# A fused decoder layer on one core: another order of work in the first expert block

**Profiler page.** One profiled execution on the slowest core, in us unless ns is written; L12 is line 12 of the kernel. 1 busy time (PEld: TensorE's weight loads), 2 busy tenths in 40 slices (PEclk: granted clock), 3 DMA queues, 4 the chain that ended last, 5 costly groups with the idle time before them and its releaser, 6 DMA issues.

```text
span 1581.6 us, 20708 instructions
## 1 busy us (share of the span) xinstructions
PE 1523.4 (96%) x7131; PEld 1068.0 (68%) x7131; DVE 1269.5 (80%) x1066; ACT 1002.0 (63%) x918; POOL 189.1 (12%) x132
## 2 busy tenths in 40 slices
PE   5999899997999999999999999999999999999997
PEld 3887655654666667666666676666666676666666
DVE  4323244458999999999999999999999999999973
ACT  5323323425677777777777777777777777777642
POOL 4000000004211111111111111111111111112000
PEclk9999799888999999999999999999999999999999
DMA  4134500244999999999999999999999999999921
GB/s 166 53 107 169 191 14 14 67 154 156 364 368 376 379 380 382 381 381 376 372 372 372 384 375 385 381 374 380 370 368 380 383 381 378 382 378 374 373 109 53
DMA packets 127393, 466.59 MB, mean 295 GB/s; under 512 B 8979, under 2 KB 9542, under 8 KB 127366
## 3 DMA queue, kind: packets, MB, share of 16 engines
q1 hardware_dynamic: 119510, 438.80, 73.3%
q0 software_dynamic: 7280, 25.33, 6.5%
q10 hardware_dynamic: 576, 2.10, 0.3%
HBM read 446.67 MB, written 19.53 MB: 295 GB/s over the span
## 4 chain that ended last, share of the span: by engine, by line
PE 92%; DVE 4%; issue 2%; ACT 1%; DMA 1%; POOL 0%; SPq 0%; POOLq 0%; ACTq 0%; DVEq 0%
PE ps L1183 44%; PE ps L1215 22%; PE ps L987 9%; PE ps L1003 4%; PE ps L1302 2%; PE ps L1065 1%; PE ps L1171 1%; PE ps L1222 1%; PE ps L1198 1%; PE ps L1055 1%; PE ps L941 1%; PE ps L1027 1%; PE ps L1088 1%; PE ps L1086 0%; PE ps L1078 0%
## 5 line engine op out<-in xcount | busy, mean ns | idle before, releaser
L1480 DVE TENSOR_TENSOR HL<-W,HL 128x2048 fp32r<-128x2048 f32 x384 | 869.6, 2284 | 55.1 <-ACT HL L771 51.2
L771 ACT ACTIVATE HL<-W 128x2048 fp32r<-128x2048 f32 x382 | 731.8, 1917 | 183.8 <-PE ps L1183 107.9
L1183 PE MATMUL ps<-HL,XTh 128*96 128x512 f32 x2048 | 565.9, 398 | 3.6 <-DVE HL L1480 3.6
L1183 PEld LDWEIGHTS ps<-HL,XTh 128*96 128x96 f32 x2048 | 324.8, 162 | 136.6 <-DVE HL L1480 4.4
L1183 PE MATMUL ps<-HL,XTl 128*96 128x512 f32 x1024 | 320.7, 395 | 0.0
L1215 PE MATMUL ps<-HL,HIDTh 128*96 128x512 f32 x1024 | 280.9, 396 | 1.7 <-DVE HIDTl L1508 1.3
L1215 PEld LDWEIGHTS ps<-HL,HIDTh 128*96 128x96 f32 x1024 | 162.7, 161 | 81.8 <-issue 13.6
L1183 PEld LDWEIGHTS ps<-HL,XTl 128*96 128x96 f32 x1024 | 165.9, 162 | 70.9
L599 POOL DMA_INDIRECT y_sums<-actT,row_of x31 | 57.1, 1842 | 951.0 <-ACT actT L825 951.0
L1215 PE MATMUL ps<-HL,HIDTl 128*96 128x512 f32 x512 | 159.6, 393 | 0.0
L1215 PEld LDWEIGHTS ps<-HL,HIDTl 128*96 128x96 f32 x512 | 82.7, 161 | 35.3
(11 more groups left out here) (271 smaller groups left out, 1385.6 us busy)
## 6 DMA issues: line engine op xcount, KB each, us to landing
W<-in_w_dram SPq DMA_DIRECT2D x384, 1024.0 KB, 8.2
wst<-in_w_in_dram SPq DMA_DIRECT2D x6, 2048.0 KB, 8.0
H<-in_x_dram SPq DMA_DIRECT2D x8, 512.0 KB, 6.3
wst<-in_w_out_dram SPq DMA_DIRECT2D x2, 2048.0 KB, 10.7
W<-in_w_ple_gate_dram SPq DMA_DIRECT2D x4, 1024.0 KB, 7.8
y_sums<-M SPq DMA_DIRECT2D x1, 2688.0 KB, 15.6
f_rows<-M ACTq DMA_DIRECT2D x4, 512.0 KB, 2.7
out_dram<-TL SPq DMA_DIRECT2D x4, 512.0 KB, 2.6
```

The costliest lines, as they stand in the source:

```text
L771: act.activation(HL[:, k % HRING, 0], w_slot(k), ACT.Copy).then_inc(w_hi, 1)
L1183: last = pe.matmul(ps[0:CAP, 2 * h + n], xt[:, c], HL[:, s, part, cc * 1024 + n * 512:cc * 1024 + (n + 1) * 512], start=(h == 0 and c == 0 ...
L1480: dve.tensor_tensor(HL[:, k % HRING, 1], w_slot(k if ready is None else k - 4), HL[:, k % HRING, 0].bitcast(F32), ALU.subtract).then_inc(w ...
```

**Old kernel.**

| | before |
|---|---|
| time, median of 3 runs | 1580.39 us (1580.03 to 1584.59) |
| profiled execution: its time, its span | 1583.35 us, 1581.6 us |
| PE busy (TensorE) | 1523.4 us, 96% |
| DVE busy (VectorE) | 1269.5 us, 80% |
| ACT busy (ScalarE) | 1002.0 us, 63% |
| POOL busy (GpSimd) | 189.1 us, 12% |
| chain that ended last: PE, DVE | 92%, 4% |
| PE busy, 370 to 380 us, granted clock | 7.69 us, 0.83 |
| PE busy, 380 to 390 us, granted clock | 6.15 us, 0.96 |
| PE busy, 390 to 400 us, granted clock | 6.16 us, 0.53 |
| PE busy, 410 to 445.4 us, granted clock | 35.40 us, 1.00 |

**Computes.**

```python
f = rms_norm(h, g_ffn)
# expert e, for the rows of its tokens:
hid = xb @ w1[e] + b1[e]                       # 1024 -> 2048
y   = clamped_swiglu(hid) @ w2[e] + b2[e]      # 1024 -> 1024
h = h + (sum over a token's 4 experts of gate * y)
ple = rms_norm(p @ w_ple_proj, g_ple)          # embedding, 256 -> 1024
h = h + sigmoid(h @ w_ple_gate) * ple
out = rms_norm(h, g_final)
```

**Patch.** It changes the order of the first block on TensorE, ScalarE and VectorE, puts a part of the token products between earlier steps, loads ScalarE's sigmoid table earlier by a small activation, scales the embedding in 16 pieces behind blocks 2 to 17, and exchanges some steps at the end. The norm weights `gffn` get another place and a later load.

```diff
+FIRST = [0, 1, 2, 3, 8, 9, 6, 7, 10, 11]
+GPARTS = 4
-                return k + 1 if k < 4 else k - 1
+                return FIRST.index(k) + 1
-                return {6: 3, 7: 4, 8: 1, 9: 2, 10: 5, 11: 6}[k]
+                return chunks(b, {6: 2, 7: 3, 8: 0, 9: 1, 10: 6, 11: 7}[k])
# GpSimd
-            for t in range(NT):
-                pool.tensor_tensor(pleo[:, t], pleo[:, t], gple, ALU.mult).then_inc(ple_scaled, 1)
+            def scale_ple(i):
+                t, w = i // GPARTS, D // GPARTS
+                n = slice((i % GPARTS) * w, (i % GPARTS + 1) * w)
+                ...
+                pool.tensor_tensor(pleo[:, t, n], pleo[:, t, n], gple[:, n], ALU.mult).then_inc(ple_scaled, 1)
             for b in range(NE - 1):
                 ...
                 add_block(b)
+                if 2 <= b < 2 + GPARTS * NT:
+                    scale_ple(b - 2)
# ScalarE
+            act.activation(gcol[:], tok[0:CAP, 0:1], ACT.Sigmoid).then_inc(gcol_ready, 1)
+            act.wait_ge(bias_in, 64)
+            act.activation(BB[:, 0:512], b1raw, ACT.Copy).then_inc(bb_hi, 1)
+            split_x(0)
             ple_square(0)
-            split_x(0)
+            choose_bias(0)
             ple_scale(0)
-            choose_bias(0)
             ple_square(1)
+            split_hi(0, 8)
             ple_scale(1)
-            act.wait_ge(bias_in, 64)
-            act.activation(BB[:, 0:512], b1raw, ACT.Copy).then_inc(bb_hi, 1)
             ple_square(2)
+            split_hi(0, 9)
             ple_scale(2)
             split_hi(0, 6)
+            split_hi(0, 7)
             ple_square(3)
+            sigmoid(0, 0)
             ple_scale(3)
-            split_hi(0, 7)
             (slot_gate and GT copied out)
+            move_out(0, 0)
-            sigmoid(0, 0)
-            for k in range(8, 11):
-                split_hi(0, k)
-            move_out(0, 0)
+            split_hi(0, 10)
             split_hi(0, 11)
# TensorE
+            slot_tokens(0, 3)
             turn_h(T3, 1)
+            slot_tokens(3, 5)
             router(T3)
-            (both halves of prow turned)
+            slot_tokens(5, 11)
             (ranks)
-            for a in range(A):
-                ...
-                last = pe.matmul(ps[0:CAP, 0, 0:NE], ohJ[:, a, :], oh_tok[:, a, :], start=(a == 0), stop=(a == A - 1))
+            slot_tokens(11, A3)
+            turn_ple(0)
+            pe.wait_ge(oh_ready, 2)
+            slot_tokens(A3, A)
+            turn_ple(1)
+            def first_expert():
+                w1_chunk(0, 0)
+                ple_tile(2)
+                w1_chunk(0, 1)
+                w1_chunk(0, 2)
+                turn_x(1)
+                w1_chunk(0, 3)
+                ple_tile(3)
+                pe.wait_ge(pp_out, NT - 1)
+                add_b1(0)
+                w1_chunk(0, 8)
+                gate_tables()
+                w1_chunk(0, 9)
+                turn_hidden(0, 0)
+                w1_chunk(0, 6)
+                w1_chunk(0, 7)
+                w2_chunk(0, 0, 0, 10, chunks(0, 10))
+                w2_chunk(0, 0, 1, 11, chunks(0, 11))
# VectorE
             split_lo(0, 0)
+            split_lo(0, 1)
             token_rows(0, T3)
             ...
-            split_lo(0, 1)
+            split_lo(0, 2)
             ...
-            split_lo(0, 2)
-            rest_x(0)
             split_lo(0, 3)
             (BB)
+            rest_x(0)
             (tables, first part)
+            split_lo(0, 8)
             (tables, second part)
-            split_lo(0, 6)
+            split_lo(0, 9)
             (Gd, own, pair)
+            split_lo(0, 6)
             clamp(0, 0)
+            swiglu(0, 0)
             split_lo(0, 7)
+            rest_hidden(0, 0)
             (row_of of the extra blocks)
-            swiglu(0, 0)
-            for k in range(8, 11):
-                split_lo(0, k)
-            rest_hidden(0, 0)
+            split_lo(0, 10)
             split_lo(0, 11)
# VectorE, tail
             gate_lo(1)
+            add_last(0)
             add_sums(1)
-            add_last(0)
+            rest_h2(0)
             gate_lo(2)
-            rest_h2(0)
             gate_lo(3)
```

More of the change, by code:

```diff
@@ L94, in hybrid_layer @@
         ktail = in_w(14336, 2, SEQ)
-        gffn = W[:, 18432:19456]
+        gffn = W[:, 22528:23552]
         H = sb("H", [P, NT, D])
@@ L413, in load_expert @@
             for k in range(NK):
-                sp.wait_ge(w_lo, b * NK + (k - 7))
+                sp.wait_ge(w_lo, chunks(0, k + 6) if first_block(b - 1) and k < 2 else b * NK + (k - 7))
                 load_chunk(sp, b, k, before_e if k in (4, 5) else e)
@@ L451, in _ @@
                     sp.wait_ge(proj, NGRP)
-                    sp.dma_start(gffn, g_ffn[0].partition_broadcast(P)).then_inc(gffn_in, 16)
                     for t in range(NT):
                         sp.dma_start(H[:, t], x[0, t * P:(t + 1) * P, :]).then_inc(x_back, 16)
+                    sp.wait_ge(rg_ready, NT)
+                    sp.dma_start(gffn, g_ffn[0].partition_broadcast(P)).then_inc(gffn_in, 16)
                 sp.dma_start(wst[:, n], wo_v[:, :, n * 512:(n + 1) * 512]).then_inc(wst_in[n], 16)
@@ L493, in _ @@
             sp.wait_ge(piece_used, (n + (NE - 1)) * NK + 8)
-            sp.wait_ge(ple_scaled, NT)
+            sp.wait_ge(ple_scaled, GPARTS * NT)
             for t in range(NT):
@@ L606, in add_block @@
                 add_rows(row_of[:, b:b + 1])
-            pool.wait_ge(gple_in, 16)
-            pool.wait_ge(pp_out, NT)
-            for t in range(NT):
-                pool.tensor_tensor(pleo[:, t], pleo[:, t], gple, ALU.mult).then_inc(ple_scaled, 1)
+            def scale_ple(i):
+                t, w = i // GPARTS, D // GPARTS
+                n = slice((i % GPARTS) * w, (i % GPARTS + 1) * w)
+                if i == 0:
+                    pool.wait_ge(gple_in, 16)
+                    pool.wait_ge(pp_out, NT)
+                pool.tensor_tensor(pleo[:, t, n], pleo[:, t, n], gple[:, n], ALU.mult).then_inc(ple_scaled, 1)
             for b in range(NE - 1):
@@ L817, in store_y @@
             def store_y(b, used, second=False):
+                act.wait_ge(gcol_ready, b + 1)
                 act.activation(gcol[:], slot_gate[:, bass.ds(b, 1)], ACT.Copy).then_inc(gcol_ready, 1)
                 act.wait_ge(piece_used, used)
-                act.wait_ge(gcol_ready, b + 1)
+                act.wait_ge(gcol_ready, b + 2)
                 if not second:
@@ L1118, in _, with slot_tokens, turn_ple @@
                 mix_out(T3, 1, c)
[L1119 to L1123, removed]
+            def slot_tokens(a0, a1):
+                for a in range(a0, a1):
+                    last = pe.matmul(ps[0:CAP, 0, 0:NE], ohJ[:, a, :], oh_tok[:, a, :], start=(a == 0), stop=(a == A - 1))
+                if a1 == A:
+                    last.then_inc(tok_done, 1)
+            def turn_ple(c):
                 for t in range(NT):
@@ L1126, in _ @@
                 last.then_inc(pt2_done, 1)
+            pe.wait_ge(oh_ready, 1)
+            pe.wait_ge(ft_out, 2 * T3 + 1)
+            slot_tokens(0, 3)
+            turn_h(T3, 1)
+            slot_tokens(3, 5)
+            router(T3)
+            slot_tokens(5, 11)
             pe.wait_ge(mk_ready, 2)
@@ L1133, in _ @@
             pe.matmul(ps[:, 7, T3 * NE:NT * NE], ones[:], PX[:, NT], start=True, stop=True).then_inc(rank_done, 1)
-            pe.wait_ge(oh_ready, 1)
-            for a in range(A):
-                if a == A3:
-                    pe.wait_ge(oh_ready, 2)
-                last = pe.matmul(ps[0:CAP, 0, 0:NE], ohJ[:, a, :], oh_tok[:, a, :], start=(a == 0), stop=(a == A - 1))
-            last.then_inc(tok_done, 1)
+            slot_tokens(11, A3)
+            pe.wait_ge(ple_ld, 32)
+            turn_ple(0)
+            pe.wait_ge(oh_ready, 2)
+            slot_tokens(A3, A)
+            turn_ple(1)
             def ple_tile(t):
@@ L1184, in w1_chunk @@
                                              start=(h == 0 and c == 0 and xt is XTh and part == 0),
-                                             stop=(h == 1 and c == NC - 1 and xt is XTl))
+                                             stop=(h == 1 and k == (7 if first_block(b) else 9) and cc == 1 and xt is XTl))
                 last.then_inc(piece_used, 1)
@@ L1223, in turn_hidden, with expert_block @@
                 last.then_inc(th_done, 1)
-            def expert_block(b, first=False):
+            def expert_block(b):
                 w1_chunk(b, 0)
-                if first:
-                    ple_tile(2)
                 w1_chunk(b, 1)
-                if not first:
-                    turn_hidden(b - 1, 1)
+                turn_hidden(b - 1, 1)
                 w1_chunk(b, 2)
@@ L1234, in expert_block @@
                 w1_chunk(b, 3)
-                if first:
-                    ple_tile(3)
-                    pe.wait_ge(pp_out, NT - 1)
                 add_b1(b)
-                if not first:
```

(20 more changed lines are left out.)

**Predicted.** TensorE was taken to set the end. First block 8 us, token products 1 and tail 1, less 0.5 for the pieces, gave 9.5 us, 1571 us; with a little more idle going, 1570 us, range 1564 to 1576 us.

**After the run.** About level: a run takes 0.45% less time than it did.

The kernel after takes 1575.42 us (median of 8 runs, 1572.12 to 1578.20), the kernel before 1581.20 us on the same chips (8 runs, 1578.59 to 1586.32). The ratio is 0.9955, 95% interval 0.9944 to 0.9966: faster by 0.45%, 5.4 to 8.9 us, about 7.1 us at the ratio itself (5.8 us between the two medians). The forecast was 1570 us, range 1564 to 1576 us. The profiled execution of after took 1578.20 us, with a span of 1576.4 us.

The account below looks back on a forecast made before the run.

Parts of the forecast that it names:

- The token products: Ahead of the first row transposes: 5.13 us of products go mostly into gaps, embedding's first tile limits the gain to about 1 us.
- both sides of the first block's sum: First block on TensorE: 8.7 us of waits and 2.4 us of slow clock removed, two waits of 1.5 us each added.
- the extra idle that was allowed on top: A little more idle than counted was expected to go, taking the forecast from 1571 to 1570 us.
- All of PE's gain reaches the end: Later expert blocks end where TensorE ends, with no wait left, so time gained in the first block reaches the end whole.
- The first block, 8 us net: First expert block on TensorE: 11.1 us of waits and slow clock can go, two waits are added, net about 8 us.
- The two waits that were foreseen: First block: gate tables wait for the last embedding rows, chunks 10, 11 for ring slots of 6, 7; 1.5 us each.
- The tail, 1 us: End of the kernel: one addition of 1.14 us leaves the chain, 1 us gained.
- The pieces, 0.5 us charged: Blocks with scaling: 16 GpSimd pieces of about 0.6 us each stretch VectorE, mostly in slack; 0.5 us lost.
- the way to a slower kernel: In 16 blocks each piece delays VectorE beyond its own length; TensorE pays 0.9 us each, 14.4 us, about 1585 us; slower 0.04.

**Why the prediction was right, and which of its steps missed.**

The forecast was 1570 us, between 1564 and 1576 us, and faster with a chance of 0.9. The time came out at 1575.42 us, ratio 0.9955 (0.9944 to 0.9966), near the slow edge of the range. The direction and the main mechanism held. The token products were forecast as 1 us gained and came out as 0.9 us lost, both sides of the first block's sum were too small, and the extra idle that was allowed on top did not come: between the router's logits and the end the traces come out 7.6 us shorter, where the sum had 9.5 us.

**The main cause.** In the old order TensorE stood still for 6.39 us in the first expert block because VectorE ran late while GpSimd scaled the embedding (382.13 to 391.94 us). VectorE's two products for the first hidden half took 2.90 and 2.72 us, where they take 0.69 us in after, and two short operations ahead of them took 1.29 and 2.32 us, where they take 0.23 and 0.18 us. The timeline of before, VectorE:

```profile
383.25 1.29 DVE L1598 TENSOR_SCALAR none<-slot_gate,tok 96x21 f32<-96x21 f32 x1 [1.25 <-ACT slot_gate L862]
384.58 2.32 DVE L1599 SCALAR_TENSOR_TENSOR row_of<-slot_gate,none 96x21 int32<-96x21 f32 x1
386.82 2.90 DVE L1499 SCALAR_TENSOR_TENSOR T<-T 96x512 f32<-96x512 f32 x1
389.76 2.72 DVE L1504 TENSOR_TENSOR HIDr<-T,SIG 96x512 f32<-96x512 f32 x1
```

The change removes this wait twice over. With the scaling alone moved into pieces the kernel took 1578.49 us, ratio 0.9969 to before, and the wait was 0.29 us. With the new order but the scaling back in one stretch it took 1576.47 us, ratio 0.9953: the hidden half is then ready 3.7 us before the scaling starts. Both together gave 0.9955: in the traces from the logits to the end the three kernels lie within 0.5 us of each other (1238.9, 1238.6 and 1238.4 us), so the gains do not add. The prediction laid the wait to GpSimd, which the kernel with only the scaling moved bears out; that the order by itself would cure it too, it did not say.

The Trainium skill says in "SBUF — State Buffer", section "Who interferes with whom", that a VectorE instruction with two SBUF inputs contends with a GpSimd instruction that reads SBUF, and that the port pair which the two engines share is an exclusive lock. The traces agree: GpSimd's four products take about 2.4 us each, the two stretched VectorE products run about as long as one of them, and with the scaling back in the new order a VectorE subtraction with one input in PSUM kept its 0.56 us in the midst of it.

**All of PE's gain reaches the end.** Right. From the second block to the last hidden transposes before took 1098.80 us and after 1098.89 us, and the five other kernels that were traced lie within 0.1 us of that.

**The first block, 8 us net.** 7.4 us behind the bias product, by the traces: 35.35 us became 27.99 us. That the net came so close is in part luck, for the two sides of the sum were both too small. Removed were not 11.1 but 14.1 us: the waits of 2.31, 6.39 and 1.30 us, and slow clock of 1.7 us on chunk 6 (4.47 us, where half of a pair at full clock is 2.77 us) and 2.4 us on the next pair. The two rows of before that the forecast left out, from the timeline and the chain:

```profile
394.74 2.02 PE L1183 MATMUL ps<-HL,XTh 128*96 128x512 f32 x4 [1.30 <-DVE HL L1480]
...
375.77 4.47 PE ps L1183 x12
```

Added were not 3 but 6.8 us. The two waits that were foreseen came, 1.98 us for the embedding's last rows and 1.63 us for chunk 10's split; two things were not foreseen: the gate tables behind the first wait ran partly at the low clock (granted 0.63; 4.51 us, where before had 2.70 us in the chain), and the second block waited 1.38 us for its rows. With the gate tables put behind chunk 9 that wait and its slow clock vanish and the stretch is 24.21 us, so the place of the tables cost 3.8 us in this trace. It need not cost all of it each time: with the load of chunk 8 held back and the tables in the same place, the wait was 1.98 us again, but the tables took 2.91 us and the stretch 26.38 us.

**The token products, 1 us gained.** This step missed: the traces show 0.9 us lost from the logits to the first row transposes, 14.29 us before and 15.17 us after. The row list does come 2.5 us sooner (6.6 us from the logits, 9.0 us before). But the gather that it starts took 8.18 us, where it took 4.83 us, and TensorE waited 1.07 us for it. The embedding's first tile stood in the way too, as the prediction said, and the 0.7 us by which it started sooner were lost again, as it took 6.59 us at a granted clock of 0.55, where it took 5.91 us. What the prediction did not see are the queues. With the token products put back in one row the list was as late as before, and the gather still took 9.42 us; with the loads of chunks 8 and 9 held back until it had landed it took 6.94 us. So weight loads that earlier splits let go lengthen it by 1.2 us in the new order; that the other 2.1 us come from chunks 6 and 7, which now lie closer ahead of it, is not shown. What this costs in the time is not shown: with the tokens back the kernel took 1575.91 us and with the load held back 1576.87 us, both the same as after within about 2.5 us.

The Trainium skill has, in "DMA: Bandwidth & Descriptors", section "Queues, rings and completion order", that a DMA engine serves the queues that have work in turns of a packet. The measured gathers agree as far as they go: 4.83 us with two chunks issued 6.7 us ahead, 9.42 us with a third one right behind them and a fourth issued 3.9 us into the gather.

**The tail, 1 us.** Right: 1.2 us in the traces (74.7 to 73.5 us). The five traced kernels with the new tail have 73.4 or 73.5 us, the one other without it 74.7 us. What ScalarE's earlier sigmoid table and the new place of `gffn` are worth by themselves no run shows.

**The pieces, 0.5 us charged, and the way to a slower kernel (0.9 us for each piece).** They cost nothing. A piece takes GpSimd about 1.2 us, not the estimated 0.6 us, and VectorE does pay for it, as the splits of the later blocks show, in the groups by form and line for 450 to 1490 us (busy us, mean ns, then idle us before them and its releaser). First after:

```profile
L1515 DVE TENSOR_TENSOR HL<-W,HL 128x2048 fp32r<-128x2048 f32 x353 | 811.6, 2324 | 39.5 <-ACT HL L780 38.4
```

and the same line of before:

```profile
L1480 DVE TENSOR_TENSOR HL<-W,HL 128x2048 fp32r<-128x2048 f32 x353 | 799.3, 2284 | 50.2 <-ACT HL L771 47.8
```

12.3 us more busy for the same 353 splits is about 0.8 us for each of 16 pieces. With the new order and the scaling back in one stretch the same splits take 799.4 us, so the pieces cause it. But VectorE's idle time before the splits falls by 10.7 us, and no block gets longer. VectorE had that much room in each block; the fear had the right size of the blow and missed that it lands in slack.

**What to carry to other kernels.**

When an engine's wait ends on an operation that runs several times its usual length, look for the second engine that is busy in the same moments, and move either one: the other engine's work into stages with slack, or the waiting work ahead of it. Two remedies for one wait do not add, so price the second by what is left after the first. A new order also has its own waits: before counting the gain, list for each step what it waits for in the new place, the slow clock that may follow a new wait, and the loads that an earlier release lets into the queues.

**What the runs showed of the hardware that was not expected.**

The same code ahead of the change runs at differing granted clock from one execution to the next. The windows from 300 to 325 us (columns: stretch, its length, busy us and instructions of PE, PEld, DVE, ACT and POOL, granted clock, DMA share, GB/s), before, then after, then the kernel with the load of chunk 8 held back:

```profile
300.00:325.00 25.00, 24.10 (x96) 17.78 (x97) 11.09 (x26) 11.15 (x11) 0.55 (x1) 0.73 0.10 31
```

```profile
300.00:325.00 25.00, 24.22 (x87) 18.91 (x88) 11.47 (x21) 11.38 (x12) 0.55 (x1) 0.59 0.07 30
```

```profile
300.00:325.00 25.00, 21.30 (x111) 14.15 (x110) 15.88 (x31) 12.38 (x14) 0.55 (x1) 1.00 0.32 112
```

In before and after TensorE stood idle for about half of the 5 us before 300 us and then ran at 0.5, the lower level of 1.2 GHz. Before came back to full speed about 11 us later, for some 4 us, and again at about 318 us; after did not until some 20 us later. The third one stood idle as long, between 300 and 305 us, and stayed at full speed, so in these traces the idle time alone does not decide it. The profiled execution of after reached the router's last logits 2.4 us later than that of before (337.99 and 335.59 us). The four other kernels with the new order ahead of the logits reached them at 333.69 to 335.59 us and the one other with the old order at 339.07 us, so this is no sign of a loss by the change. The eight runs of after spread over 6 us, their mean clock from 0.977 to 0.981, the higher clocks on the faster runs. That is why effects of 1 or 2 us are told here from marks within a trace, and left open where the runs cannot show them.
